# Two layers with squared-relu MLPs on one core: order of splits, product emptying and norm weights in the MLPs, and how the weight sums are formed

**Profiler page.** How to read it: one execution, slowest core, us unless ns; L and a number is a source line. 1 busy time by engine, 2 the same in 40 slices (tenths; PEclk the granted TensorE clock), 3 DMA queues, 4 the chain that set the end, 5 groups by cost and what they waited for, 6 DMA issues and landing times.

```text
span 2165.0 us, 28091 instructions
## 1 busy us (share of the span) xinstructions
PE 2147.4 (99%) x11666; PEld 1854.1 (86%) x11666; DVE 1565.4 (72%) x1947; ACT 1072.1 (50%) x1222; POOL 26.4 (1%) x71
## 2 busy tenths in 40 slices
PE   9999999999999999999999999999999999999997
PEld 9988788988888888888898888889888888888886
DVE  6688664566798766698955664546667896667988
ACT  6453564444454444455544444545545454445543
POOL 1000000000000000000001010000000000000000
PEclk9999999999999999999999999999999999999999
DMA  8454445577666766666566655556776667666665
GB/s 257 150 169 162 150 148 179 175 214 216 212 212 196 262 193 193 193 210 197 192 197 205 190 190 163 186 192 190 233 215 206 212 202 261 193 192 192 209 224 180
DMA packets 259870, 428.08 MB, mean 198 GB/s; under 512 B 13668, under 2 KB 167440, under 8 KB 259488
## 3 DMA queue, kind: packets, MB, share of 16 engines
q1 hardware_dynamic: 258256, 422.47, 61.2%
q0 software_dynamic: 1456, 3.81, 0.7%
q10 hardware_dynamic: 32, 0.01, 0.0%
HBM read 415.76 MB, written 10.50 MB: 197 GB/s over the span
## 4 chain that ended last, share of the span: by engine, by line
PE 95%; DVE 4%; ACT 0%; issue 0%; POOL 0%; DVEq 0%; POOLq 0%; ACTq 0%
PE bank L2277 25%; PE bank L2279 12%; PE bank L2408 10%; PE bank L2407 10%; PE bank L2409 10%; PE bank L2248 5%; PE bank L2250 5%; PE bank L2249 5%; PE bank L2290 3%; PE bank L2292 3%; PE bank L2291 3%; DVE wl L1261 1%; PE bank L2524 1%; PE bank L2338 1%; PE bank L2545 0%; PE bank L2554 0%
## 5 line engine op out<-in xcount | busy, mean ns | idle before, releaser
L1261 DVE TENSOR_TENSOR wl<-raw,wh 128x2048 fp32r<-128x2048 f32 x376 | 860.5, 2290 | 262.5 <-ACT wh L711 258.9
L711 ACT ACTIVATE wh<-raw 128x2048 fp32r<-128x2048 f32 x376 | 721.1, 1919 | 421.7 <-DVE raw L1530 188.9
L2277 PE MATMUL bank<-XHL,wh 128*128 128x512 f32 x2368 | 810.2, 390 | 0.0
L2279 PE MATMUL bank<-XHL,wl 128*128 128x256 f32 x2368 | 654.3, 276 | 0.0
L2277 PEld LDWEIGHTS bank<-XHL,wh 128*128 128x128 f32 x2368 | 444.5, 188 | 93.3 <-issue 0.2
L2279 PEld LDWEIGHTS bank<-XHL,wl 128*128 128x128 f32 x2368 | 444.5, 188 | 0.3
L2407 PE MATMUL bank<-wh,hh 128*128 128x512 f32 x744 | 290.0, 390 | 1.7 <-DVE wl L1261 1.7
L2408 PE MATMUL bank<-wl,hh 128*128 128x512 f32 x744 | 289.5, 389 | 0.0
L2409 PE MATMUL bank<-wh,hl 128*128 128x512 f32 x744 | 289.4, 389 | 0.0
L2248 PE MATMUL bank<-wh,XHL 128*128 128x512 f32 x576 | 229.5, 398 | 0.7 <-DVE XHL L1269 0.7
L2250 PE MATMUL bank<-wh,XHL 128*128 128x512 f32 x576 | 224.7, 390 | 0.0
(11 more groups left out here) (404 smaller groups left out, 2148.2 us busy)
## 6 DMA issues: line engine op xcount, KB each, us to landing
raw<-in_mlp_w_dram SPq DMA_DIRECT2D x128, 1024.0 KB, 5.6
raw<-in_w_up_dram SPq DMA_DIRECT2D x64, 1024.0 KB, 5.4
raw<-in_w_down_dram SPq DMA_DIRECT2D x64, 1024.0 KB, 5.5
raw<-in_fox_w_in_dram SPq DMA_DIRECT2D x48, 1024.0 KB, 5.1
raw<-in_w_in_dram SPq DMA_DIRECT2D x40, 1024.0 KB, 4.9
raw<-in_w_out_dram SPq DMA_DIRECT2D x16, 1024.0 KB, 4.9
raw<-in_fox_w_out_dram SPq DMA_DIRECT2D x16, 1024.0 KB, 5.0
kept_turned<-XHL SPq DMA_DIRECT2D x12, 512.0 KB, 7.3
```

The source lines that it names most:

```text
L711: act.activation(slot(wh, b, j), slot(raw, b, j), ACT.Copy).then_inc(hi_ready, 1)
L1261: dve.tensor_tensor(slot(wl, b, j), slot(raw, b, j), slot(wh, b, j).bitcast(F32), ALU.subtract)\
L2277: pe.matmul(bk[:, :].rearrange("p (s t) -> p s t", s=2), sh, XHL[:, k, :, :], start=k == 0, stop=False, skip_group_check=True)
L2279: mm = pe.matmul(bk[:, 0:TOK], sl, XH[:, k, :], start=False, stop=k == KT - 1, skip_group_check=True)
```

**Timings so far.**

| what | value |
|---|---|
| time, median of 3 (lowest, highest) | 2166.05 us (2165.87, 2166.65) |
| the profiled execution: its own time / its span | 2166.78 us / 2165.0 us |
| granted TensorE clock | 0.999 |
| TensorE (PE) busy | 2147.4 us, 99% |
| VectorE (DVE) busy | 1565.4 us, 72% |
| ScalarE (ACT) busy | 1072.1 us, 50% |
| share of the chain that ended last: PE, DVE | 95%, 4% |

**Computes.**

```python
def hybrid_layer(x, ...):                      # first block
    ...                                        # state space and attention mixer
    x = x + jnp.concatenate([y_ssd, y_att], axis=-1) @ w_out
    u = rmsnorm(x, g_mlp) @ w_up               # 256x2048 @ 2048x8192
    return x + jnp.square(jax.nn.relu(u)) @ w_down   # 256x8192 @ 8192x2048

def second_block(x, ...):                      # DEPTH is 1, so the mixer is fox_attention
    h = fox_attention(rmsnorm_2(x, norm_g[0, 0]), ...)
    x = x + rmsnorm_2(h, norm_g[0, 1])
    h = sqrelu_mlp(rmsnorm_2(x, norm_g[0, 2]), mlp_w1[0], mlp_w2[0])
    return x + rmsnorm_2(h, norm_g[0, 3])
```

**Patch.** Four things. In the up panels, on ScalarE and VectorE, a step of `hidden` now stands behind the split of the following slot instead of its own. In the last pass of each MLP (`half and c`), `products` and ScalarE's eviction before it stand behind the split of slot 15 instead of slot 14; this holds for both MLPs. The two multiplications by the norm's weights (`last_gain`, second MLP) move from slots 5 and 10 to 13 and 14. The weight sums of a seven-product slot are formed with other signs, so that two of them take one instruction of 128x1024 elements (three VectorE additions where there were four); the signs in `combos_sums`, `products` and the direct sums follow.

```diff
 # ScalarE; the same two edits on VectorE
-                            hidden(j, half, n, b + n)
+                            if n or j:
+                                hidden((j - 1) % 4, half, n - (j == 0), b + n - (j == 0))
...
-                            if c == 0 and s < 2:
-                                hidden(s, half, UP, b + UP)
-                            if s == UNITS[-1] + 2:
+                            if c == 0 and s < 3:
+                                hidden((s - 1) % 4, half, UP - (s == 0), b + UP - (s == 0))
+                            if s == UNITS[-1] + (3 if half and c else 2):
                                 act.wait_ge(chunk_used, after_slot(bp, UNITS[-1]))
...
 # VectorE
-                            if half and c and m == 3 and s in (5, 10):
-                                last_gain(s // 5 - 1)
+                            if half and c and m == 3 and s in (13, 14):
+                                last_gain(s - 13)
...
 # VectorE, pair_slot
-                    dve.tensor_tensor(w[1], w[1], w[3], ALU.add).then_inc(mixed_right, 1)
+                    dve.tensor_tensor(w[1], w[3], w[1], ALU.subtract).then_inc(mixed_right, 1)
                     dve.wait_ge(mixed_right, n + 1)
-                    dve.tensor_tensor(t1, w[0], w[1], ALU.add).then_inc(mixed_part, 1)
+                    dve.tensor_tensor(ts[:, 2, :], w[0], w[1], ALU.add).then_inc(mixed_part, 1)
                     dve.wait_ge(mixed_part, n + 1)
-                    dve.tensor_tensor(t0, t1, w[3], ALU.subtract)
-                    dve.tensor_tensor(t2, t1, w[2], ALU.add).then_inc(mixed_sums, 1)
+                    dve.tensor_tensor(ts[:, 0:2, :], slot(raw, b + s // 4, j)[:, 2:4, :],
+                                      ts[:, 2:3, :].broadcast_to([P, 2, 512]), ALU.subtract).then_inc(mixed_sums, 1)
...
 # products, the same turn of sign in combos_sums, direct, direct_first and last_sums
-                    dve.tensor_tensor(r1, q6[:, :], r0, ALU.subtract).then_inc(freed[1][0], 1)
+                    dve.tensor_tensor(r1, q6[:, :], r0, ALU.add).then_inc(freed[1][0], 1)
```

More of the change, by code:

```diff
@@ L1501, in combos_sums @@
                     dve.wait_ge(sq_ready, 2 * u + 2)
-                    dve.tensor_tensor(s0, a22, a21, ALU.subtract).then_inc(comb_part, 1)
-                    dve.tensor_tensor(s2, a21, a11, ALU.subtract)
+                    dve.tensor_tensor(s0, a22, a21, ALU.add).then_inc(comb_part, 1)
+                    dve.tensor_tensor(s2, a11, a21, ALU.subtract)
                     dve.wait_ge(comb_part, 2 * n + 1)
-                    dve.tensor_tensor(s1, a11, s0, ALU.add).then_inc(comb_part, 1)
+                    dve.tensor_tensor(s1, s0, a11, ALU.subtract).then_inc(comb_part, 1)
                     dve.wait_ge(comb_part, 2 * n + 2)
@@ L1528, in pair_slot @@
                         dve.wait_ge(turned_kept, 96 * (m // 3 + 1))
-                    (t0, _, _), (t1, _, _), (t2, _, _) = mixes(i)
-                    dve.tensor_tensor(w[1], w[1], w[3], ALU.add).then_inc(mixed_right, 1)
+                    ts = TS[i % 2]
+                    dve.tensor_tensor(w[1], w[3], w[1], ALU.subtract).then_inc(mixed_right, 1)
                     dve.wait_ge(mixed_right, n + 1)
-                    dve.tensor_tensor(t1, w[0], w[1], ALU.add).then_inc(mixed_part, 1)
+                    dve.tensor_tensor(ts[:, 2, :], w[0], w[1], ALU.add).then_inc(mixed_part, 1)
                     dve.wait_ge(mixed_part, n + 1)
-                    dve.tensor_tensor(t0, t1, w[3], ALU.subtract)
-                    dve.tensor_tensor(t2, t1, w[2], ALU.add).then_inc(mixed_sums, 1)
+                    dve.tensor_tensor(ts[:, 0:2, :], slot(raw, b + s // 4, j)[:, 2:4, :],
+                                      ts[:, 2:3, :].broadcast_to([P, 2, 512]), ALU.subtract).then_inc(mixed_sums, 1)
                     dve.wait_ge(mixed_sums, n + 1)
@@ L1567, in products @@
                     dve.wait_ge(pair_part, n + 1)
-                    dve.tensor_tensor(r0, r1, p5[:, :], ALU.subtract).then_inc(pair_part, 1)
+                    dve.tensor_tensor(r0, r1, p5[:, :], ALU.add).then_inc(pair_part, 1)
                     dve.wait_ge(pair_part, n + 2)
@@ L1573, in products @@
                     dve.wait_ge(pair_part, n + 3)
-                    dve.tensor_tensor(r0, r1, p5[:, :], ALU.subtract).then_inc(freed[3][0], 1)
+                    dve.tensor_tensor(r0, r1, p5[:, :], ALU.add).then_inc(freed[3][0], 1)
                     dve.wait_ge(*freed[3])
@@ L1582, in direct @@
                     dve.wait_ge(pair_part, n + 4)
-                    dve.tensor_tensor(RB[:, 0, :], side[2][:, :], RB[:, 1, :], ALU.subtract).then_inc(pair_part, 1)
+                    dve.tensor_tensor(RB[:, 0, :], side[2][:, :], RB[:, 1, :], ALU.add).then_inc(pair_part, 1)
                     add(0, 0, side[0][:, :])
@@ L1597, in direct_first @@
                     dve.wait_ge(pair_part, parts(m, half, 1) + 4)
-                    dve.tensor_tensor(RB[:, 0, :], acc[o % 2][1][:, :], RB[:, 1, :], ALU.subtract)\
+                    dve.tensor_tensor(RB[:, 0, :], acc[o % 2][1][:, :], RB[:, 1, :], ALU.add)\
                        .then_inc(acc_freed[o % 2][1], 1)
@@ L1619, in mlp @@
                                 lo(b + n, j)
-                            hidden(j, half, n)
+                            if n or j:
+                                hidden((j - 1) % 4, half, n - (j == 0))
                     for c in range(2):
@@ L1624, in mlp @@
                             pair_slot(bp, half, c, s)
-                            if c == 0 and s < 2:
-                                hidden(s, half, UP)
+                            if c == 0 and s < 3:
+                                hidden((s - 1) % 4, half, UP - (s == 0))
                             if half == 0 and c == 0 and m == 3 and s == 7:
@@ L2129, in summed_up @@
                         dve.wait_ge(pair_part, parts(3, 1, 1) + 4)
-                        dve.tensor_tensor(RB[:, 0, :], src, RB[:, 1, :], ALU.subtract).then_inc(pair_part, 1)
+                        dve.tensor_tensor(RB[:, 0, :], src, RB[:, 1, :], ALU.add).then_inc(pair_part, 1)
                         dve.wait_ge(pair_part, parts(3, 1, 1) + 5)
@@ L2434, in seven @@
                 w11, w_right, w21, w22 = ([slot(z, b + s // 4, j)[:, q, :] for z in (wh, wl)] for q in range(4))
-                t1, t2, t4 = ([th, tl] for _, th, tl in mixes(i))
+                t4, t1, t2 = ([th, tl] for _, th, tl in mixes(i))
                 s1, s2, s3, s4 = (combo(m, i, q)[1:] for q in range(4))
```

**Estimate beforehand.** TensorE was taken as the bound, 2147.4 us busy of a 2165.0 us span. Sum: 2166.05 + 4.1 (first MLP's stall) - 0.9 (second MLP's gain) = 2169.2 us, range 2166.0 to 2170.8.

**After the run.** The kernel needs nearly the same time, 0.23% more.

The changed kernel takes 2171.35 us (median of 13 executions, 2170.65 to 2172.47); the kernel before took 2166.57 us beside it (13 executions, 2165.69 to 2167.81). The ratio is 1.0023, with a 95% interval of 1.0016 to 1.0030: slower, by 4.8 us.

What follows compares the result with a forecast made beforehand.

Steps and rivals of the forecast that it cites:

- TensorE stands idle for some 4.1 us in front of the turns, since these wait for the products, and the products for slot 15's split.: End of first MLP's last pass: products start 4.3 us later, L1574 ends about 1075.4, TensorE idles some 4.1 us.
- This comes onto the time nearly whole,: First MLP: TensorE is the bound before and after, so its 4.1 us of idling adds nearly whole.
- A later wait might absorb the stall, and then 2165.2 us.: Strongest counter-case: TensorE's later waits, in the next projection, absorb the first MLP's stall; only the tail's gain remains, 2165.2 us.
- Slot 15's low half comes 1.37 us earlier for TensorE in the second MLP, but only 0.9 us reaches the end.: Second MLP's last pass: TensorE's 1.37 us wait goes; of the 1.4 us about 0.9 us reaches the end.
- The weight sums and the up splits return next to nothing.: Weight sums on VectorE and up splits ahead of emptying: next to nothing, as no TensorE wait there ends on them.

**Why the prediction was wrong.**

The main cause of the measured outcome is one step of the change: the products of the first MLP's last pass were put behind slot 15's split. Done alone on the kernel before, it costs 5.85 us (2172.31 against 2166.46); with it alone taken out of the changed kernel, the time is 2164.98 us, 1.5 us below before. So the step costs about 6 us, the rest of the change gives about 1.5, and the measured sum is +4.8 us where the prediction had +3.2 (2169.2 us, with a range up to 2170.8; measured 2171.35). The direction and the place were right. The size of one term was not, and a smaller error in the gain went the other way.

*TensorE stands idle for some 4.1 us in front of the turns, since these wait for the products, and the products for slot 15's split.* Right: 3.95 us, with the products starting at 1070.72 instead of 1066.80 us. Each engine works through its own list in order. The sums that the products take up were in the banks at about 1065.6 us, when TensorE's last product of slot 12 (1065.24, 0.39 us long) was done. ScalarE stood idle up to 1066.56, waiting for slot 15's load, and did its eviction of these banks only behind the split, at 1068.38; VectorE was idle for 2.57 us before its own part of the split, and took up the products behind it. The Trainium skill, "TensorE: Matmul & The Clock Gate", in its opening table, calls the queues of ScalarE and VectorE strictly first in, first out; this trace agrees, by the 0.9 us in which ScalarE was idle with the eviction ready behind the split.

*This comes onto the time nearly whole,* that is, as 4.1 us. This is the step that failed: the idle time came whole, and more came behind it, which the prediction had put at nothing. While TensorE stood idle its granted clock fell from 1.00 to 0.50 (1.2 GHz), and it came back only at about 1080 us, five microseconds after TensorE had work again. Eight turns took 1.97 us instead of 1.03, products of 512 columns 0.63 instead of 0.39. From the first turns to the second it took 6.07 us, against 3.61 in the kernel before: 2.5 us more. With the wait left as it was and the idle time filled with transposes that nobody reads, the clock stayed at 1.00 and the time was 2169.17 us: 2.2 us less than the changed kernel's 2171.35. The term measured about 6 us, not 4.1. The Trainium skill describes this in "TensorE: Matmul & The Clock Gate", Part 1, on the HAM clock gate: an idle TensorE is set back to 1.2 GHz, and has to be busy for a while before it gets 2.4 GHz again. The trace agrees on both levels.

*A later wait might absorb the stall, and then 2165.2 us.* It did not: none of TensorE's later waits in the attention or the second MLP lasts over 0.8 us, and the delay is not made up. Against the kernel before, TensorE's rows run 6.1 us behind at the second turns (1081.08 against 1074.96) and 6.3 us behind at 2130 us.

*Slot 15's low half comes 1.37 us earlier for TensorE in the second MLP, but only 0.9 us reaches the end.* That not all of it reaches the end was right, but the tail gave less still, and a second gain was missed. The second MLP's part alone (its products behind slot 15's split, the norm weights behind 13 and 14) took 2165.14 us, 1.3 us below before. The tail gave 0.55 us in its trace, and some 0.35 us in that of the changed kernel; VectorE comes to the sums directly from the products, so that TensorE's lead is worth little. Slot 15's high half also began later than assumed: 0.5 us after the end of slot 12 before (2137.93), about 0.85 us after it in the changed kernel (2143.95), where it waited for the load; this is an estimate from the rows of TensorE, which by then ran 5.65 us behind those of before. Another 0.65 us had not been forecast at all: the norm weights, ahead of slot 12, had made VectorE late and TensorE wait at 2132 us, and the change took that wait away.

*The weight sums and the up splits return next to nothing.* Right. With them and the second MLP's part the time is 2164.98 us, with the second MLP's part alone 2165.14: 0.16 us apart, less than the executions of either differ. And in the trace of the kernel that has both but not the first MLP's move, TensorE neither gains nor loses against the kernel before from 410 us, ahead of the first MLP, to 2131 us: it is 0.9 us ahead at either end.

**What to carry to other kernels.**

When a unit that is 99% busy is made to wait, price the wait and what follows it: here 3.95 us of idleness cost about 6, since the clock stayed low for some microseconds of the work behind it (five in the changed kernel's trace). Before emptying is moved behind a split, look for everyone who waits for the emptying; the same move was harmless in one MLP and cost 5.85 us in the other, since only there TensorE wanted the banks for a next stage, 0.3 us after they had come free. An instruction that waits for a load should not stand ahead of ready work that the busiest engine needs; where the wait can't be avoided, filler on TensorE can keep its clock, which was worth 2.2 us here.

**What the runs showed of the hardware that was not expected.**

The low clock outlasted the idleness by different times in the two traces that have it: in the changed kernel it came back about 5.1 us after TensorE had work again, with the products of the first MLP moved alone about 2.8 us. With nearly the same idle time (3.95 and 3.88 us) the stretch between the two groups of turns was 6.07 us in the one and 5.03 in the other, against 3.61 us (1071.35 to 1074.96) in the kernel before. Whether it also shows in the scatter of the times is open: the executions of these two kernels spread over 1.8 and 2.4 us and those of the kernel with the filler over 0.7 us, but those of the kernel before, whose trace shows no fall of the clock there, over 2.1 and 1.4 us.

A VectorE instruction that takes one operand twice, as a broadcast, took no longer than the two instructions in its place: the two weight sums of 128x512 elements took 0.69 us each before, and the one of 128x1024 takes 1.23 us.
